# Branch norms, gating and merge in one block, and the end of the program in token rows

**Profiler page.** One profiled execution on the slowest core, in us unless ns is written; L12 is line 12 of the kernel. 1 busy time (PEld: TensorE's weight loads), 2 busy tenths in 40 slices (PEclk: granted clock), 3 DMA queues, 4 the chain that ended last, 5 costly groups with the idle time before them and its releaser, 6 DMA issues. The chain is left out here.

```text
span 3659.5 us, 46958 instructions
## 1 busy us (share of the span) xinstructions
PE 3315.2 (91%) x18642; PEld 2694.2 (74%) x18642; DVE 2272.3 (62%) x2960; ACT 1458.0 (40%) x1921; POOL 320.5 (9%) x213
## 2 busy tenths in 40 slices
PE   7998989999999998999999878899878979999993
PEld 5887678888888887777777678787556757777772
DVE  5467756656565247577775366575642338888883
ACT  5216713212123136432233334343332227777771
POOL 0020000000000000000000024311100012222221
PEclk8999989999999999999999989999988979999997
DMA  6640014443442221166652165011014259999981
GB/s 233 205 142 12 1 46 127 142 145 127 158 128 70 64 68 41 47 184 193 200 171 62 28 201 173 13 59 35 1 36 112 70 201 337 379 372 370 378 307 71
DMA packets 368645, 522.44 MB, mean 143 GB/s; under 512 B 19664, under 2 KB 309072, under 8 KB 342864
## 3 DMA queue, kind: packets, MB, share of 16 engines
q1 hardware_dynamic: 358992, 503.21, 41.2%
q0 software_dynamic: 9472, 16.80, 1.3%
HBM read 484.81 MB, written 51.90 MB: 147 GB/s over the span
## 5 line engine op out<-in xcount | busy, mean ns | idle before, releaser
L268 DVE TENSOR_TENSOR lo<-exp_raw,exp_hi 128x2048 fp32r<-128x2048 f32 x192 | 439.0, 2290 | 63.4 <-ACT exp_hi L3310 62.6
L3310 ACT CAST exp_hi<-exp_raw 128x2048 fp32r<-128x2048 f32 x192 | 366.3, 1912 | 112.8 <-PE exp_down_acc L263 51.0
L261 PE MATMUL ffn_acc<-normed_hi,up_w_hi 128*128 128x512 f32 (+1 forms) x1056 | 378.1, 358 | 9.5 <-DVE lo L647 6.1
L262 PE MATMUL ffn_acc<-lo,up_w_hi 128*128 128x512 f32 (+1 forms) x1056 | 377.9, 358 | 0.0
L261 PEld LDWEIGHTS ffn_acc<-normed_hi,up_w_hi 128*128 128x128 f32 x1056 | 199.9, 189 | 43.5 <-issue 6.7
L419 DVE SCALAR_TENSOR_TENSOR aside_w<-aside_w,aside_c 128x1024 f32<-128x1024 f32 x176 | 211.5, 1233 | 27.6 <-DMA aside_w<-in_ada_t 19.9
L262 PEld LDWEIGHTS ffn_acc<-lo,up_w_hi 128*128 128x128 f32 x1056 | 200.6, 190 | 32.2
L261 PE MATMUL ffn_acc<-gated_hi,down_w_hi 128*128 128x512 f32 (+1 forms) x528 | 191.1, 362 | 16.3 <-DVE lo L268 16.0
L263 PE MATMUL ffn_acc<-normed_hi,up_w_lo 128*128 128x512 f32 (+1 forms) x528 | 190.1, 360 | 0.0
L262 PE MATMUL ffn_acc<-lo,down_w_hi 128*128 128x512 f32 (+1 forms) x528 | 189.7, 359 | 0.0
L1296 ACT ACTIVATE conv<-ffn_acc,vecs 128x768 f32<-128x768 f32 (+1 forms) x88 | 73.1, 881 | 290.8 <-PE ffn_acc L263 290.8
(11 more groups left out here) (566 smaller groups left out, 8874.7 us busy)
## 6 DMA issues: line engine op xcount, KB each, us to landing
exp_raw<-in_w_experts SPq DMA_DIRECT2D x192, 1024.0 KB, 8.0
aside_w<-in_ada_t SPq DMA_DIRECT2D x176, 512.0 KB, 6.4
up_w<-in_ffn_up SPq DMA_DIRECT2D x88, 512.0 KB, 5.4
x_rows<-dn_zero SPq DMA_DIRECT2D x42, 384.0 KB, 5.3
y_rows<-dn_zero SPq DMA_DIRECT2D x42, 384.0 KB, 5.3
ada_w<-in_ada_first SPq DMA_DIRECT2D x8, 1024.0 KB, 12.1
v<-in_ada_t SPq DMA_DIRECT2D x16, 512.0 KB, 6.1
down_w<-in_ffn_down SPq DMA_DIRECT2D x16, 512.0 KB, 4.1
```

Source lines behind the costliest of these rows:

```text
L261: nc.tensor.matmul(out, left[0], right[0], start=start, stop=False)
L262: nc.tensor.matmul(out, left[0], right[1], start=False, stop=False)
L268: return engine.tensor_tensor(lo, value, hi.bitcast(F32), ALU.subtract)
L3310: nc.scalar.copy(hi[slot(e, j)][:], raw[tile(e, j)][:]).then_inc(tile_hi[j], 1)
```

**Starting point.**

| | before |
|---|---|
| median of 3 runs (range) | 3666.3 us (3662.84 to 3666.91) |
| profiled execution | 3661.34 us |
| its span | 3659.5 us |
| PE busy | 3315.2 us (91%) |
| DVE busy | 2272.3 us (62%) |
| ACT busy | 1458.0 us (40%) |
| POOL busy | 320.5 us (9%) |
| first merge product | 2760.65 us |
| last expert output copied out | 3594.57 us, for 1.01 us |

**Computes.**

```python
def _rmsnorm(x, g):
    xf = x.astype(F32)
    y = xf * lax.rsqrt(jnp.mean(xf * xf, axis=-1, keepdims=True) + NORM_EPS)
    return (y * g.astype(F32)).astype(x.dtype)
...
def _gated_rmsnorm(o, z, g):
    bsz, n, h, dv = o.shape
    y = o * lax.rsqrt(jnp.mean(o * o, axis=-1, keepdims=True) + NORM_EPS) * g.astype(F32)
    y = y * jax.nn.silu(z.astype(F32).reshape(bsz, n, h, dv))
    return y.reshape(bsz, n, h * dv).astype(z.dtype)
...
    def merge(parts, odn, ohg):
        br_dn = _gated_rmsnorm(odn, parts[1], dn_norm_g) @ w_br_dn
        br_hg = _gated_rmsnorm(ohg, parts[7], hg_norm_g) @ w_br_hg
        gate_dn, gate_hg = jnp.split(parts[8], 2, axis=-1)
        return (jax.nn.sigmoid(gate_dn) * br_dn + jax.nn.sigmoid(gate_hg) * br_hg) @ w_out
...
        x = x + mod_x[5] * f_x.reshape(bsz, n_lat, d)
    return _rmsnorm(x, g_final)
```

**Patch.**

`head_norm` and `times` for the branches become part of `merge`. The weights of the first two gate tiles are loaded and split in the block before. In the merge block TensorE runs gate products of tiles 0 and 1 between the sums of squares and the spreading of the roots; the branch products of a tile come after the gate products of the tile that follows it. In `moe` the tokens and a row of weights are turned into token rows, and the experts' input and output tiles lie in the room of `K.x`. `finish` takes the place of `combine`, the last `norm` and `store`: it works on 128 tokens at a time with the features along the rows, norms by a product with a diagonal of the inverse roots, which also turns the result back, and stores each 128 tokens by themselves; its block clears no semaphores. The diff, cut to its core:

```diff
-    def block(self):
+    def block(self, last=False):
         mine, self.fresh = self.fresh, []
+        if last:
+            self.spent = []
...
-            dve.wait_ge(self.full[u], 16)
+            dve.wait_ge(self.full[u], 16 * self.halves[u])
...
+def merge(K, h, w_in, o, z, hi, lo, gates, wb, w_dn, w_hg, gain, m, following):
     nc = K.nc
+    bv = [w.rearrange("(c p) n -> p c n", p=P) for w in (w_dn, w_hg)]
+    wide = lambda t, n: t[:, n, :].rearrange("p (s c n) -> p s c n", s=2, c=HEADS)
+    wg, wgh, wgl = gates.raw, gates.hi, gates.lo
...
+        ss = acc[:, 0, 2, :]
+        spread = [acc[:, 0, 3, :], acc[:, 1, 2, :], acc[:, 1, 3, :]]
...
+            branch_in(0)
+            branch_in(1)
             following.load(sp)
-            with sp.Fori(0, KD // 2) as it:
-                for u in range(2):
-                    cols = at((it * 2 + u) * P, P)
-                    sp.wait_ge(acc_full[u], it + 1)
-                    for s in range(2):
-                        sp.dma_start(wg[u][:, :, s, :], gv[:, :, s, cols]).then_inc(w_full[u], 16)
-                        sp.dma_start(wb[u][:, s], bv[s][:, :, cols]).then_inc(w_full[u], 16)
+            sp.wait_ge(gate_done, 1)
+            gate_in(2)
+            for n in range(1, tiles - 1):
+                if n + 2 < tiles:
+                    sp.wait_ge(gate_done, n + 1)
+                    gate_in(n + 2)
+                if n + 1 < tiles:
+                    sp.wait_ge(branch_done, n)
+                    branch_in(n + 1)
...
+            def gate(n, s, some=range(KD)):
+                if n >= 2 and some[0] == 0:
+                    pe.wait_ge(g_low[n % 2], n // 2)
+                    pe.wait_ge(sig_full, n - 1)
+                for c in some:
+                    last = products(nc, acc[:, n % 2, s, :], (wgh[n % 2][:, c, s, :], wgl[n % 2][:, c, s, :]),
+                                    [t[:, c, 0:TX] for t in h], c == 0, c == KD - 1)
+                return last
+            def branches(n):
+                pe.wait_ge(b_low[n % 2], n // 2 + 1)
+                if n >= 2:
+                    pe.wait_ge(multiplied, n - 1)
+                for s in range(2):
+                    for c in range(HEADS):
+                        if n == 0:
+                            pe.wait_ge(ready, s * HEADS + c + 1)
+                        last = products(nc, acc[:, n % 2, 2 + s, :], (wbh[n % 2][:, s, c, :], wbl[n % 2][:, s, c, :]),
+                                        (hi[:, s * HEADS + c, :], lo[:, s * HEADS + c, :]), c == 0, c == HEADS - 1)
+                last.then_inc(branch_done, 1)
+            def stretch(n):
+                if n >= 3:
+                    pe.wait_ge(scaled, n - 2)
+                row = rows[:, n:n + 1].broadcast_to([chunks, P])
+                nc.tensor.matmul(spread[n % 3], row, root_hi[:], start=True, stop=False)
+                nc.tensor.matmul(spread[n % 3], row, root_lo[:], start=False, stop=True).then_inc(spread_full, 1)
+            gate(0, 0)
+            for n in range(chunks):
+                pe.wait_ge(sq_full, n + 1)
+                nc.tensor.matmul(ss[0:chunks, :], pick[:, KD - 1 - n:KD - 1 - n + chunks], sq[:, n % 2, :],
+                                 start=(n == 0), stop=(n == chunks - 1)).then_inc(summed, 1)
+            gate(0, 1).then_inc(gate_done, 1)
+            gate(1, 0)
+            pe.wait_ge(split, 1)
+            for n in range(3):
+                stretch(n)
+            gate(1, 1, range(0, 3))
+            for n in range(3, 5):
+                stretch(n)
+            gate(1, 1, range(3, 6))
+            for n in range(5, 7):
+                stretch(n)
+            gate(1, 1, range(6, KD)).then_inc(gate_done, 1)
+            stretch(7)
+            pe.wait_ge(scaled, chunks)
+            branches(0)
+            for n in range(2, tiles):
+                gate(n, 0)
+                gate(n, 1).then_inc(gate_done, 1)
+                branches(n - 1)
+            branches(tiles - 1)
...
+            for n in range(chunks):
+                if n >= 2:
+                    act.wait_ge(summed, n - 1)
+                nc.scalar.activation(sq[:, n % 2, :], o[:, n, :], ACT.Square).then_inc(sq_full, 1)
+            hi_branch(0)
+            hi_branch(1)
+            act.wait_ge(inverted, 1)
+            nc.scalar.activation(rstd[:], rstd[:], ACT.Sqrt).then_inc(rooted, 1)
+            sigmoid(0)
+            hi_gate(2)
+            for n in range(chunks):
+                act.wait_ge(scaled, n + 1)
+                nc.scalar.copy(hi[:, n, :], z[:, n, :]).then_inc(hi_done, 1)
+            sigmoid(1)
+            for n in range(2, tiles):
+                if n + 1 < tiles:
+                    hi_gate(n + 1)
+                hi_branch(n)
+                if n == tiles - 1:
+                    following.high(act)
+                sigmoid(n)
...
+            def weigh(n):
+                nc.vector.scalar_tensor_tensor(z[:, n, :], o[:, n, :], gain[n], z[:, n, :], ALU.mult, ALU.mult).then_inc(weighed, 1)
+            def scale(n):
+                dve.wait_ge(spread_full, n + 1)
+                nc.vector.tensor_tensor(z[:, n, :], z[:, n, :], spread[n % 3], ALU.mult).then_inc(scaled, 1)
+            def low(n):
+                dve.wait_ge(hi_done, n + 1)
+                lo_of(nc.vector, lo[:, n, :], z[:, n, :], hi[:, n, :]).then_inc(ready, 1)
+            def combine(n):
+                dve.wait_ge(sig_full, n + 1)
+                dve.wait_ge(branch_done, n + 1)
+                nc.vector.tensor_tensor(sig[:, n % 2], sig[:, n % 2], acc[:, n % 2, 2:4, :], ALU.mult).then_inc(multiplied, 1)
+                dve.wait_ge(multiplied, n + 1)
+                nc.vector.tensor_tensor(m[:, n, :], sig[:, n % 2, 0, :], sig[:, n % 2, 1, :], ALU.add).then_inc(out, 1)
+            nc.vector.tensor_copy(rows[:], ident[0:chunks, 0:chunks])
+            for n in range(chunks):
+                weigh(n)
+            low_branch(0)
+            low_branch(1)
+            dve.wait_ge(summed, chunks)
+            nc.vector.tensor_scalar(rstd[:], ss[0:chunks, :], 1.0 / P, EPS, ALU.mult, ALU.add)
+            dve.drain()
+            nc.vector.reciprocal(rstd[:], rstd[:]).then_inc(inverted, 1)
+            dve.wait_ge(rooted, 1)
+            nc.vector.tensor_copy(root_hi[:], rstd[:])
+            dve.drain()
+            lo_of(nc.vector, root_lo[:], rstd[:], root_hi[:]).then_inc(split, 1)
+            dve.wait_ge(weighed, chunks)
+            for n in range(chunks):
+                scale(n)
+                if n >= 1:
+                    low(n - 1)
+            low(chunks - 1)
+            low_gate(2)
+            for n in range(tiles):
+                combine(n)
+                if n + 3 < tiles:
+                    low_gate(n + 3)
+                if n + 2 < tiles:
+                    low_branch(n + 2)
...
-            y = [K.sb(ex, f"exp_y{u}", [MB, D]) for u in range(2)]
-            xr = [K.sb(ex, f"exp_x{u}", [MB, D]) for u in range(2)]
+            flat = K.x.rearrange("p c t -> p (c t)")
+            y, xr = ([flat[0:MB, (2 * n + u) * D:(2 * n + u + 1) * D] for u in range(2)] for n in range(2))
...
+            pool.wait_ge(turned, 2 * NTX + 1)
+            for u in range(2):
+                nc.gpsimd.memset(xr[u], 0.0).then_inc(blank, 1)
...
+            for t in range(NTX):
+                pe.wait_ge(rows_out, NTX + t - 1)
+                for c in range(KD):
+                    last = nc.tensor.transpose(tp[:, t % 2, c * P:(c + 1) * P], K.x[:, c, t * P:(t + 1) * P], ident)
+                last.then_inc(turned, 1)
+            pe.wait_ge(rows_out, 2 * NTX - 1)
+            for c in range(KD):
+                one = K.mod[:, 0, 40 + c:41 + c]
+                last = nc.tensor.matmul(tp[:, 0, c * P:(c + 1) * P], one.broadcast_to([P, P]), ident, start=True, stop=True)
+            last.then_inc(turned, 1)
+            pe.wait_ge(rows_out, 2 * NTX)
             for n in range(WARM):
-                nc.tensor.matmul(tp[:, 0, 0:512], ident, K.consts[:, 0:512], start=True, stop=True)
+                nc.tensor.matmul(tp[:, 1, 0:512], ident, K.consts[:, 0:512], start=True, stop=True)
...
+            for t in range(NTX):
+                act.wait_ge(turned, NTX + t + 1)
+                nc.scalar.copy(tokens[:, t, :], tp[:, t % 2, :]).then_inc(rows_out, 1)
+            act.wait_ge(turned, 2 * NTX + 1)
+            nc.scalar.copy(weight[:], tp[:, 0, :]).then_inc(rows_out, 1)
...
+def finish(K, gate, dest, y_rows, tokens, weight, out):
...
+        block = ctx.enter_context(K.block(last=True))
...
+        @block.scalar
+        def _(act):
+            def first_half(t):
+                act.wait_ge(got[0][t], 16)
+                nc.scalar.activation(f[:, t, :], rows[:, 0, t, :], ACT.Copy, scale=gate[:, 0, t:t + 1]).then_inc(halved, 1)
+            def root(t):
+                act.wait_ge(summed, t + 1)
+                nc.scalar.activation(square[:], total[:, t, :], ACT.Square, accum_out=ss[:, t:t + 1])
```

(230 more changed lines are left out.)

52 lines of the change are left out of this document (15 added, 37 removed).

**Predicted.** TensorE was taken to set the merge's pace once it runs, and DMA, busy at 0.99, the expert stage's. Subtracting merge and end gains: 3666.3 - 33 - 20 = 3613 us, range 3600 to 3631.

**After the run.** Run time went down by 1.8%.

| | before | after |
|---|---|---|
| median, measured together (range) | 3666.61 us (3662.84 to 3667.11, 4 runs) | 3598.73 us (3596.15 to 3603.17, 4 runs) |
| ratio, 95% interval | | 0.9818 [0.9801, 0.9835] |
| profiled execution, its span | 3661.34 us, 3659.5 us | 3603.17 us, 3601.3 us |
| PE busy | 3315.2 us (91%) | 3322.1 us (92%) |
| DVE busy | 2272.3 us (62%) | 2266.4 us (63%) |

No engine works noticeably less; work was moved into idle time.

What follows compares the result with a forecast made beforehand.

Steps and rivals of the forecast that it cites:

- the merge term: Stretch from head norm's squares through merge: gate products run in TensorE's idle time, 185 us becomes 152 us, 33 less.
- wait for the last split branches: In the new merge: TensorE's remaining wait for split branches, put at 6 us of the 152 us.
- hole and merge: Before the change: 50 us with TensorE doing little ahead of the merge, plus 576 products in 135 us, 185 us.
- spreading the roots: In the new merge: a TensorE step put at 4 us of the 152 us.
- The experts: Expert stage: token rows turned before warm-up products may hold back the first expert; 0 to 4 us lost, likeliest 0.
- The end: After the experts: last tile summed some 20 us after first gather, normed and stored in 12 more; saves about 20 us.
- the clears: Idle of 11.22 us before the end's gathers: 5 us of it clears semaphores and is dropped, counted within the 20 us.
- The rival without any gain: Norm chain still holds TensorE, warm-up delays experts 8 us, new passes eat the end's gain: 3675 us; chance of slower 0.02.

**Why the prediction was right on the mechanism and short in size.**

**The main cause.** The kernel took 67.9 us less (3666.61 to 3598.73 us). The larger part comes from TensorE, which no longer stands idle between the z products and the merge: with the new merge block alone the kernel took 3625.59 us against 3662.96 us, 37.4 us less. The rest comes from the new end: with it alone the kernel took 3641.17 us, 21.8 us less. In the traces of the kernels before and after, the two stretches give 39.7 and 22.2 us.

**The step that failed** is the size of the merge term, above all its wait for the last split branches, put at 6 us and measured at 0.78 us. The prediction put hole and merge at 185 us before and 152 us after, 33 us apart. The trace shows 187.9 us, from the end of the last z product to the end of the last branch product, and 148.2 us: 39.7 us apart. The 6.7 us between 33 and 39.7 have two sides:
- After, the stretch is 3.8 us shorter than forecast. The wait took 5.2 us less. The 576 products took 134.0 us, 1.0 us less than the 135 forecast. Against these stand 1.4 us more for spreading the roots (5.4 us instead of 4: the 22.1 us from 2727.19 to 2749.29 us hold it and 72 gate products of 0.232 us) and 0.9 us at the block's start, which was not counted.
- Before, the stretch is 2.9 us longer than forecast. The z products end at 2708.7 us and not at about 2711, so the hole is 52.0 us instead of 50, and the 576 products took 135.9 us instead of 135, since the first eleven of them ran at half clock (0.43 us from start to start).

How the 6 us were reckoned is not on record. The runs show why hardly any wait is left. VectorE's norm chain goes from the end of the sums of squares to the last scaled chunk. With the gate products held back it took 18.2 us (2714.67 to 2732.85 us). The work put beside it, 72 gate products and the spreading, takes 22.1 us, so TensorE is the longer side. It even holds the chain up: the split roots are ready at 2735.40 us, and TensorE begins to spread them at 2738.58 us, when its gate products allow it. The 0.78 us at the end are the scaling of the last chunk (0.69 us) behind its spreading.

On the pace of a product, the Trainium skill (the page "TensorE: Matmul & The Clock Gate", section "Wait — 56ns, not 53.3ns?") gives 426.7 ns from start to start at 512 columns with the clock down and 215.7 ns with it up. The first agrees with the 0.43 us of the kernel whose gate products were held back, with the granted clock at 0.50; at 1.00 the split products of the kernel after run at 0.232 us (the last 456 in 105.9 us), 8% above the second.

**The mechanism was right, and it has two shares.** The prediction said that the gate products fill the hole. With those products held back until the branches are split, the rest unchanged, the kernel took 3615.09 us, and its stretch from the last z copy to the last branch product 163.9 us, against 147.7 us with them and 187.5 us in the kernel before. So filling gives 16.2 us and the shorter hole 23.6 us.

Filling cannot give the 22.3 us that its 96 products last (96 x 0.232 us), because TensorE stands still for only 13.6 us without it: the rest of that hole goes to the sums of squares and the spreading, which it does in either order. With the products in the hole 1.7 us of waiting are left, so 11.9 us are saved. The other 4.2 us go with the clock: after 8 us of standing still the granted clock was 0.50, the spreading took 7.7 us instead of 5.4, and the merge's 576 products took 135.9 us instead of 134.0.

The hole is shorter for two reasons that the traces show and no run separates. The first products need no load any more: in the kernel before the transfers were issued from 2742.95 us on and the first product began at 2760.65 us, 17.7 us later. And multiplication and splits run chunk by chunk beside the scaling instead of in a block of their own (10 us, 2732.91 to 2742.6 us). Together these are 27.7 us, 4 more than the 23.6 measured; VectorE now makes low parts ahead of the norm (2.36 us for the branch weights of the first two tiles) and between the scalings.

**The experts lost nothing, as forecast.** The token rows are turned before the warm-up products, and in the kernels with that change the first expert starts 0.7 to 2.2 us later after the merge than in the kernel before. From the last branch product to the last expert copy it is 697.0 us instead of 698.0. The granted clock in the first expert's first 20 us is 0.91 instead of 0.78; that this made up for the later start is not shown.

**The end was right in its mechanism, and its sum was not.** The prediction put the gain at 20 us, clears included. Its own parts give more: from the first gather to the end 51 us before and 20 + 12 us after are 19 us, and the clears 5 more, 24 us. Measured are 22.2 us: from the last expert copy to the program's end 42.7 us instead of 64.9. The parts erred both ways. With the clears alone put back, the first gather came 14.0 us after that copy instead of 9.6 us, so the clears of the expert block's 61 semaphores are 4.4 us, about 0.07 us each; the other 17.9 us lie behind the first gather. There the three VectorE passes took 1.28, 1.22 and 1.23 us, as estimated, and the last 128 tokens were summed at 3591.27 us, 23.0 us after the first gather where 20 were forecast. What comes behind that took 10.0 us, not 12. (The rival without any gain has a slip too: 3666.3 and 8 us are 3674 us, not 3675.)

**What the traces do not settle.** The forecast gain was 53 us and the measured one 67.9 us. Of the 14.9 us between them the merge explains 6.7, the end 2.2 and the experts 1.0. The other 5.0 us lie outside the stretches that the change rebuilds, which give 62.9 us in the traces; the interval of the ratio, 60 to 73 us, holds both figures. With the rebuilt stretches as measured the forecast would have been about 3603 us, inside its range. So the wrong size of the merge term does not by itself put the result 1.3 us below the range, and the cause of the 5.0 us stays open. The median of one kernel moves by a similar amount: in a later measurement the kernel before took 3662.96 us instead of 3666.61, and with that the gain would be 64.2 us. The two parts measured alone add up to 59.2 us.

**What to carry to other kernels.**

Where the critical engine stands idle in front of a stage, look for work of that stage that does not need the result being waited for, and make its operands ready one stage earlier; but count separately what the shorter wait gives by itself, which was the larger share here (23.6 of 39.8 us). To size the wait that is left, set the length of the chain on the other engines against the length of the work that is put beside it: here 18 us of chain alone against 22 us of work, which leaves only the chain's last step to wait for. Measure the chain without the work beside it, since the work can hold it up (20.6 us from VectorE's first step on the sums of squares to the last scaled chunk, instead of 16.0). At the end of this program the clears that nobody needed were on the path in full (4.4 us), and so was the store: in one piece the program ended 7.8 us after the last normed row was written (3651.7 to 3659.5 us), in four pieces 3.7 us after (3597.6 to 3601.3 us).

**What the runs showed that was not expected.**

An unchanged stage long before the merge ran at two paces. Its rows, first of the kernel after, then of the kernel with the hole not filled, which is the same up to the merge (count, shortest/median/longest in ns, first and last start):

```profile
L265 PE MATMUL gr_acc<-gr_w_hi,lo x288: 276/280/415, 2403.9 to 2506.8; 128*128 128x256 f32 x144
```

```profile
L265 PE MATMUL gr_acc<-gr_w_hi,lo x288: 275/276/277, 2402.9 to 2500.4; 128*128 128x256 f32 x144
```

The windows of the two kernels, at the stage's start and in it:

```profile
2395.00:2420.00 25.00, 21.74 (x151) 20.53 (x150) 13.87 (x12) 8.00 (x17) 0.00 (x0) 0.93 0.09 28
2420.00:2445.00 25.00, 25.00 (x215) 25.00 (x214) 10.62 (x7) 9.55 (x21) 7.10 (x2) 1.00 0.28 85
```

```profile
2395.00:2420.00 25.00, 21.74 (x173) 20.69 (x173) 13.04 (x10) 8.05 (x17) 0.00 (x1) 1.00 0.04 14
2420.00:2445.00 25.00, 25.00 (x223) 25.00 (x222) 14.18 (x10) 9.93 (x21) 7.12 (x2) 1.00 0.27 85
```

It took 102.9 us in one and 97.5 us in the other. The execution that began the stage with the granted clock at 0.93 also ran 215 instead of 223 products in each 25 us afterwards, with the clock back at 1.00. The other four traces divide in the same way: with the new end alone and in the kernel before the clock at the start was 1.00 and the stage took 97.6 us; with the new merge alone and with the clears put back it was 0.93 and the stage took 102.6 and 102.8 us. The 5.3 us between the kernels after and before cover the 4.7 us by which the profiled execution of the kernel after was late before its merge. Its three other timed executions had spans 4.8 to 7.0 us shorter, which would fit the faster pace, but they have no trace. What sets the pace is open.
